# Smaller expert steps, more overflow blocks, gapped weight arrays and earlier weight loads in a hybrid decoder layer

### Which function is being tuned?

```python
h2 = rmsnorm(x, g_ffn)
# top-1 of 4 groups, then top-2 of that group's 8 experts: 2 of 32 for each token
for g in range(N_GROUPS):
    a = jnp.einsum('td,edf->tef', t, w_gate[g])     # D = 1024, F = 512
    u = jnp.einsum('td,edf->tef', t, w_up[g])
    hid = jax.nn.silu(a) * u * combine[:, g, :, None]
    out = out + jnp.einsum('tef,efd->td', hid, w_down[g])
x = x + out
gate = jax.nn.sigmoid(rmsnorm(x, g_ple) @ w_ple_gate)
x = x + gate * (p @ w_ple_proj)
return rmsnorm(x, g_final)
```

### What was edited?

Base steps have 160 rows (a block of 128 and one of 32), overflow steps one block of 128 rows, and there are 31 of them, one after each base step from the second on. The weights come in two arrays, gate and up in one and down in the other, in runs of 1,024 numbers with a gap of 32 behind each; direct loads and casts read the runs, the overflow's indirect loads read rows with their gaps. Overflow gate and up weights get two buffers; down weights keep one. The loads of experts 0 and 1 and the down weights of 2 are issued in the drain, those of 2 and 3 before the first gathers. The embedding's inputs and the tail's weights are asked for later in the list of steps.

```diff
-NOVF = 15
-OB = 256
+BASE = 160
+NOVF = 31
+OB = 128
+RUN = 1056
 for _E in range(NE):
     STEPS.append(("b", _E))
-    if _E >= 2 and _E % 2 == 0:
-        STEPS.append(("o", _E // 2 - 1))
+    if _E >= 1:
+        STEPS.append(("o", _E - 1))
 def step_blocks(s):
-    b0 = 2 * j if kind == "b" else 2 * NE + 2 * j
-    return b0, b0 + 1
+    return [(2 * j, P), (2 * j + 1, BASE - P)] if kind == "b" else [(2 * NE + j, P)]
...
-    wall_d = dt("wall", [NE, P, 12288], F32, kind="ExternalInput").ap()
+    wgu_d = dt("wgu", [NE, P, 8, RUN], F32, kind="ExternalInput").ap()
+    wdn_d = dt("wdn", [NE, P, 4, RUN], F32, kind="ExternalInput").ap()
+    wpart = lambda E, k: wgu_d[E, :, 4 * k:4 * k + 4, 0:1024] if k < 2 else wdn_d[E, :, :, 0:1024]
...
# gateup
+                    n = step_rows(s)
-                                ins = pe.matmul(bank(b)[:, q * 256:(q + 1) * 256], lhsT=w_[:, c, f * P:(f + 1) * P],
-                                                rhs=hTs[s % 2][:, c, :], start=(c == 0), stop=(c == 7))
+                                ins = pe.matmul(bank(b)[:, q * n:(q + 1) * n], lhsT=w_[:, c // 2, c % 2, f * P:(f + 1) * P],
+                                                rhs=hTs[s % 2][:, c, 0:n], start=(c == 0), stop=(c == 7))
# down
-                            ins = pe.matmul(bank(6 + dh), lhsT=hid[s % 2][:, fc, h * P:(h + 1) * P],
+                            ins = pe.matmul(bank(6 + dh)[0:n, :], lhsT=hid[s % 2][:, fc, h * P:h * P + n],
...
# cast_expert, load_gu, load_d
-                        pool.dma_start(out=wbf_d[E, :, sl], in_=wall_d[E, :, sl]).then_inc(*pcL[g].do(3 * m + k))
+                        pool.dma_start(out=wbf_d[E, :, sl].rearrange("p (j n) -> p j n", j=4), in_=wpart(E, k)).then_inc(*pcL[g].do(3 * m + k))
-                    pool.dma_start(out=wds[E % NWD], in_=wall_d[E, :, 8192:12288].rearrange("p (c d) -> p c d", c=4)).then_inc(*ld.do(n))
+                    pool.dma_start(out=wds[E % NWD], in_=wpart(E, 2)).then_inc(*ld.do(n))
# GpSimd, in the drain
+                    if s == 36:
+                        load_gu(0)
+                        load_d(0)
+                    if s == 38:
+                        load_gu(1)
+                    if s == 39:
+                        load_d(1)
+                    if s == 41:
+                        load_d(2)
...
+                def load_ovg(j):
+                    if j >= 2:
+                        pool.wait_ge(*e_u.at(2 * STEP_OF["o", j - 2] + 1))
+                    pool.indirect_dma_start(wovg[j % 2], None, wgur, bass.IndirectOffsetOnAxis(ap=oidx[:, j:j + 1], axis=0),
+                                            bounds_check=breg(NE * P - 1), oob_is_err=False).then_inc(*wovL[j % 2].do(j // 2))
+                def load_ovd(j):
                     if j >= 1:
-                        pool.wait_ge(*e_d.at(4 * STEP_OF["o", j - 1] + 3))
-                    pool.indirect_dma_start(wov, None, wallr, bass.IndirectOffsetOnAxis(ap=oidx[:, j:j + 1], axis=0),
+                        pool.wait_ge(*e_d.at(2 * HALF0[STEP_OF["o", j - 1] + 1] - 1))
+                    pool.indirect_dma_start(wovd, None, wdnr, bass.IndirectOffsetOnAxis(ap=oidx[:, j:j + 1], axis=0),
...
                 pool.wait_ge(*t_hb.at(31))
-                for E in range(2):
-                    load_gu(E)
-                    load_d(E)
-                load_d(2)
...
+                load_gu(2)
+                load_gu(3)
+                for i, w in enumerate(wovg + [wovd]):
+                    pool.memset(w.bitcast(F32), 0.0).then_inc(*e_zero.do(6 + i))
...
                 for i in range(4):
                     gather(i)
...
-                load_gu(2)
-                load_gu(3)
-                pool.memset(wov.bitcast(F32), 0.0).then_inc(*e_zero.do(4))
-                load_ov(0)
+                load_ovg(0)
+                load_ovg(1)
+                load_ovd(0)
                 for s in range(NS):
+                    if s > 0:
+                        k, j = STEPS[s - 1]
+                        if k == "o" and j + 2 < NOVF:
+                            load_ovg(j + 2)
                     if s + 4 < NS:
                         gather(s + 4)
                     if s > 0:
+                        if k == "o" and j + 1 < NOVF:
+                            load_ovd(j + 1)
                         scatter(s - 1)
-                        if k == "o" and j + 1 < NOVF:
-                            load_ov(j + 1)
...
-                    if 0 <= s - 5 < NT:
+                    if 0 <= s - 44 < NT:
-                    if s == 40:
+                    if s == 60:
                         pool.dma_start(out=Wpg, in_=wpg_d.rearrange("(c p) n -> p c n", p=P)).then_inc(*wpgL.do(0))
```

More of the change, by code:

```diff
@@ L23 @@
 CAP = 256
-NOVF = 15
-OB = 256
+BASE = 160
+NOVF = 31
+OB = 128
+NTH = 15
 TWO_PI = 6.283185307179586
@@ L28 @@
 GELU_S = 0.044715 ** 0.5
-NB = 2 * NE + 2 * NOVF
+NB = 2 * NE + NOVF
 NU = 32
@@ L34 @@
 NS = NE + NOVF
-RW = 51840
+RW = 53152
+RUN = 1056
 STEPS = []
@@ L46, in step_blocks, with step_rows, half_before @@
     kind, j = STEPS[s]
-    b0 = 2 * j if kind == "b" else 2 * NE + 2 * j
-    return b0, b0 + 1
+    return [(2 * j, P), (2 * j + 1, BASE - P)] if kind == "b" else [(2 * NE + j, P)]
+def step_rows(s):
+    return sum(n for _, n in step_blocks(s))
+HALF0 = [0]
+for _s in range(NS):
+    HALF0.append(HALF0[-1] + len(step_blocks(_s)))
+NH = HALF0[NS]
+def half_before(s, h):
+    return max([HALF0[t] + h for t in range(s) if len(step_blocks(t)) > h], default=-1)
 class Ev:
@@ L137, in build @@
     out_d = dt("out", [T_OWN, D], F32, kind="ExternalOutput").ap()
-    wallr = wall_d.rearrange("e p n -> (e p) n")
+    wgur, wdnr = [a.rearrange("e p j n -> (e p) (j n)") for a in (wgu_d, wdn_d)]
+    wpart = lambda E, k: wgu_d[E, :, 4 * k:4 * k + 4, 0:1024] if k < 2 else wdn_d[E, :, :, 0:1024]
     with ExitStack() as st:
@@ L227, in build @@
         wds = [Z(4096, BF16).rearrange("p (c d) -> p c d", c=4) for _ in range(NWD)]
-        Gb = [Z(2 * D, BF16).rearrange("p (h d) -> p h d", h=2) for _ in range(4)]
+        G0 = [Z(D, BF16) for _ in range(4)]
+        G1 = [Z(D, BF16) for _ in range(2)]
         assert Z.off <= zoneX, (Z.off, zoneX)
-        hTs = [Z(8 * 256, BF16).rearrange("p (c t) -> p c t", c=8) for _ in range(2)]
-        hid = [Z(4 * 256, BF16).rearrange("p (c t) -> p c t", c=4) for _ in range(2)]
-        sgs = [Z(512) for _ in range(2)]
+        hTs = [Z(8 * BASE, BF16).rearrange("p (c t) -> p c t", c=8) for _ in range(2)]
+        hid = [Z(4 * BASE, BF16).rearrange("p (c t) -> p c t", c=4) for _ in range(2)]
+        sgs = [Z(2 * BASE) for _ in range(2)]
         Yb = [Z(D) for _ in range(NY)]
[L234 to L237, removed]
+        wovg = [Z(8 * RUN, BF16) for _ in range(2)]
+        wovd = Z(4 * RUN, BF16)
+        wov_g, wov_u = [[w.rearrange("p (k j n) -> p k j n", k=2, j=4)[:, k, :, 0:1024].rearrange("p j (c f) -> p j c f", c=2) for w in wovg]
+                        for k in range(2)]
+        wov_d = wovd.rearrange("p (j n) -> p j n", j=4)[:, :, 0:1024]
         disp_off = Z.off
@@ L247, in build @@
         xt = [Rt[:, zone0 + 1024 * i:zone0 + 1024 * (i + 1)] for i in range(NT)]
-        wov_off = disp_off - 6144
+        wov_off = disp_off - 6 * RUN
         g_off = zone0 + 4 * 4096 + 3 * 2048
@@ L275, in build @@
         on512 = Z(32)
-        desc8 = Z(8); e256 = Z(32); thr = Z(7)
+        desc8 = Z(8); e256 = Z(32); thr = Z(NTH)
         nbk, End, adj = Z(32), Z(32), Z(32)
         cmpt = Z(NOVF * 32)
-        cmp1 = cmpt[:, 0:32 * 7].rearrange("p (e j) -> p e j", e=32)
+        cmp1 = cmpt[:, 0:32 * NTH].rearrange("p (e j) -> p e j", e=32)
         cmp2 = cmpt.rearrange("p (b e) -> p b e", b=NOVF)
@@ L330, in build, with gtile @@
         wdpL = [land(f"wdpL{i}") for i in range(NWD)]
+        def gtile(s, h):
+            return G0[s % 4] if h == 0 else G1[STEPS[s][1] % 2]
         def gu_land(E):
@@ L338, in d_land @@
             return (wdpL if E in PC else wdcL)[E % NWD], len(same)
-        wovL = land("wovL")
-        GL = [[land(f"GL{i}{h}") for h in range(2)] for i in range(4)]
+        wovL, wovdL = [land(f"wovL{i}") for i in range(2)], woutL.later(1)
+        GL0 = [land(f"GL0{i}") for i in range(4)]
+        GL1 = [land(f"GL1{i}") for i in range(2)]
         YS = [land(f"YS{i}") for i in range(NY)]
         zaL = [land(f"zaL{i}") for i in range(4)]
-        wpgL, wppL, gfinL = idL.later(1), woutL.later(1), colpL.later(1)
+        wpgL, wppL, gfinL = idL.later(1), idL.later(2), colpL.later(1)
         p16L = [wlxL.later(3), wlx2L.later(1), winL.later(2)]
@@ L455, in store @@
                     sp.dma_start(out=out_d[i * P:(i + 1) * P, :], in_=xt[i]).then_inc(*outS.do(i))
-                nblk = 2 * NS
+                nblk = NH
                 for i in range(NY):
@@ L745, in etrans @@
                 def etrans(s):
-                    for h in range(2):
-                        pe.wait_ge(*GL[s % 4][h].at(s // 4))
```

(133 more changed lines are left out.)

38 lines of the change are left out of this document (19 added, 19 removed).

### Where does the old version spend its time?

One profiled execution on the slowest core, in us unless ns is written; L12 is line 12 of the kernel. 1 busy time (PEld: TensorE's weight loads), 2 busy tenths in 40 slices (PEclk: granted clock), 3 DMA queues, 4 the chain that ended last, 5 costly groups with the idle time before them and its releaser, 6 DMA issues.

```text
span 1372.7 us, 25862 instructions; the slowest of 8 cores (1343.6 to 1372.7 us)
## 1 busy us (share of the span) xinstructions
PE 1062.9 (77%) x7783; PEld 703.5 (51%) x7882; DVE 694.6 (51%) x1231; ACT 675.4 (49%) x1105; POOL 591.9 (43%) x727
## 2 busy tenths in 40 slices
PE   2545567788888875827699999999997999484874
PEld 1212224444555553526477777777775777352332
DVE  2787678889989875563122222222221222025686
ACT  3776668888877772202233333333332333123674
POOL 6667664535452222105334445444443444111454
PEclk9656688889999987856899999999999999797997
DMA  9998999999888999296999999999999799937994
GB/s 200 193 137 138 147 142 134 140 145 138 130 179 123 137 135 200 104 163 118 236 204 232 236 229 238 232 236 235 224 197 240 191 227 218 234 124 267 272 289 154
DMA packets 75110, 258.09 MB, mean 188 GB/s; under 512 B 24025, under 2 KB 30937, under 8 KB 55648
## 3 DMA queue, kind: packets, MB, share of 16 engines
q0 software_dynamic: 48160, 142.47, 64.5%
q1 hardware_dynamic: 26816, 113.96, 25.8%
HBM read 432.78 MB, written 111.15 MB: 396 GB/s over the span
## 4 chain that ended last, share of the span: by engine, by line
PE 43%; DMA 17%; DVE 15%; issue 11%; ACT 7%; POOL 4%; DVEq 1%; another core or an unknown queue 1%; ACTq 0%; POOLq 0%; SPq 0%
PE ps L775 17%; DMA yscr<-sb_R 9%; PE ps L792 9%; PE ps L493 3%; DMA sb_R<-wall,sb_R 3%; DMA sb_R<-sb_R 3%; DVE sb_R L1182 3%; PE ps L753 2%; DVE sb_R L1278 2%; PE ps L838 2%; PE ps L657 1%; DMA sb_R<-wall 1%; POOL sb_R L1724 1%; DMA sb_R<-ident 1%; DVE sb_R L1178 1%
## 5 line engine op out<-in xcount | busy, mean ns | idle before, releaser
L775 PE MATMUL ps<-sb_R 128*128 128x256 bf16 x3008 | 354.3, 277 | 24.2 <-DMA sb_R<-wall,sb_R 20.3
L775 PEld LDWEIGHTS ps<-sb_R 128*128 128x128 bf16 x3008 | 297.1, 99 | 80.6 <-issue 26.0
L1884 POOL DMA_INDIRECT yscr<-sb_R x94 | 94.9, 1009 | 303.2 <-DVE sb_R L1641 291.2
L1633 DVE TENSOR_TENSOR sb_R<-sb_R,ps 128x512 bf16<-128x512 f32 x94 | 64.5, 688 | 281.7 <-PE ps L775 254.3
L792 PE MATMUL ps<-sb_R 128*128 128x512 bf16 x705 | 169.2, 380 | 24.8 <-DVE sb_R L1633 22.3
L1641 DVE COPY sb_R<-ps 128x512 f32<-128x512 f32 x94 | 65.0, 692 | 192.1 <-PE ps L792 107.8
L1075 ACT ACTIVATE sb_R<-ps 128x512 f32<-128x512 f32 x94 | 56.0, 598 | 195.0 <-PE ps L775 181.2
L1869 POOL DMA_INDIRECT sb_R<-h2scr,sb_R x94 | 97.4, 1036 | 72.4 <-DVE sb_R L1610 44.1
L1082 ACT COPY sb_R<-ps 128x512 f32<-128x512 f32 x94 | 55.8, 593 | 147.0 <-PE ps L792 92.5
L1069 ACT COPY sb_R<-ps 128x1024 bf16<-128x1024 bf16 x94 | 90.8, 1015 | 75.1 <-PE ps L753 70.3
L792 PEld LDWEIGHTS ps<-sb_R 128*128 128x128 bf16 x752 | 70.8, 97 | 93.2 <-issue 26.0
(11 more groups left out here) (250 smaller groups left out, 2021.9 us busy)
## 6 DMA issues: line engine op xcount, KB each, us to landing
sb_R<-wall POOLq DMA_DIRECT2D x57, 1024.0 KB
wbf<-wall POOLq DMA_DIRECT2D x39, 1024.0 KB, 25.2
sb_R<-wbf SPq DMA_DIRECT2D x39, 1024.0 KB
sb_R<-xin SPq DMA_DIRECT2D x48, 512.0 KB, 17.0
sb_R<-yscr SPq DMA_DIRECT2D x16, 1024.0 KB, 8.4
xscr<-sb_R SPq DMA_DIRECT2D x16, 512.0 KB, 3.3
sb_R<-xscr SPq DMA_DIRECT2D x16, 512.0 KB, 9.1
out<-sb_R SPq DMA_DIRECT2D x16, 512.0 KB, 6.1
```

The costliest lines, as they stand in the source:

```text
L775: ins = pe.matmul(bank(b)[:, q * 256:(q + 1) * 256], lhsT=w_[:, c, f * P:(f + 1) * P], rhs=hTs[s % 2][:, c, :], start=(c == 0), stop=(c == 7))
L1884: pool.indirect_dma_start(y_d, bass.IndirectOffsetOnAxis(ap=didx[:, blk:blk + 1], axis=0), Yb[k % NY], None, bounds_check=breg(2 * T_OWN - ...
```

### How long did it take before?

| what | before |
|---|---|
| time, median of 3 | 1378.01 us |
| profiled execution, its own time | 1374.24 us |
| its span (slowest core) | 1372.7 us |
| spans of the 8 cores | 1343.6 to 1372.7 us |
| TensorE (PE) busy | 1062.9 us, 77% |
| VectorE (DVE), ScalarE (ACT), GpSimd (POOL) busy | 694.6, 675.4, 591.9 us |
| DMA moved | 258.09 MB, mean 188 GB/s |
| chain that ended last | PE 43%, DMA 17%, DVE 15%, issue 11% |

### What happened to the run time?

New time over old: 1.0627, so slower.

The changed kernel takes 1463.81 us (median of 4 runs, 1461.43 to 1477.12), the kernel before 1378.22 us beside it: a ratio of 1.0627, 95% interval 1.0577 to 1.0677. It is slower by 86 us; 1320 us had been forecast. Ratios and their intervals leave out executions that ran slow as a whole on half of the chip; medians do not. The profiled execution spans 1459.8 us on its slowest core, and all cores are slower (1422.7 to 1459.8 us, before 1343.6 to 1372.7).

A forecast was written before the change was run, and what follows sets the result against it. DMA was taken to bound the expert stage: 119 MB at 230 GB/s after 640 us ends near 1155, about 20 of waits makes 1177, 60 us earlier; the tail loses perhaps 3. Forecast 1320 us, range 1280 to 1362.

The forecast's parts named there:

- Overflow blocks are nearly empty and fetch no weights; with 160 places most still will.: Expert stage: the queue's 142.47 MB is already accounted for, so most overflow blocks would fetch no weights at 160 places.
- Waits for scatters and single-buffered down weights in one ordered queue ... should cost about 20.: Expert stage: these waits and GpSimd's indirect DMAs add about 20 us, so the stage ends near 1177 us.
- TensorE's work falls by 58 us, to 485.: Expert stage: 32 base and 31 overflow steps make about 485 us, where 47 steps made 543.
- the sum had 15.3: TensorE's time in the expert stage, summed by step: 9.0 us for a 160-row step, 6.3 for an overflow step.
- DMA sets the end near 1155 us.: Expert stage: DMA needs about 515 us after 640, more than TensorE, and so sets the end near 1155 us.
- The sum had 119 MB at 230 GB/s: Expert stage's DMA: about 136 MB, some 7 MB moved ahead, the remaining 119 after 640 us taking about 515 us.
- The earlier requests: Asking for experts 0 to 2 in drain and dispatch moves some 7 MB ahead, where DMA was idle 22 per cent.
- The rival, that gapped runs make loads 20% dearer and the time 1392 us.: 60 MB of casting loads 20 per cent dearer through smaller packets: 74 us back, 1392 us; chance of slower overall 0.07.
- The tail loses 3 us.: After the expert stage: the 133 us tail loses perhaps 3 us because its weights are asked for later.

### Why was the prediction wrong?

The main cause: with 160 places an expert, three to five overflow blocks of every core are filled, and each brings an expert's weights a second time, 3.244 MB, through a stage whose DMA engines were already full (busy share 1.02 in the middle of the stage before). With these transfers left out and all else kept, the kernel took 1386.54 us in place of 1463.81, ratio to before 1.0030 in place of 1.0627: 6.0 points, more than nine tenths of the 6.3 lost. It goes by dose: the cores with three, four and five filled blocks got back 55, 72 and 81 us in the profiled executions, 16 to 18 us a block.

- **"Overflow blocks are nearly empty and fetch no weights; with 160 places most still will."** This step failed. That they were empty was read from the 142.47 MB of GpSimd's queue before, which holds for a limit of 256 places; for 160 no row of the trace says anything, and the spread of the experts' loads was assumed. The queue then carried 152.20 to 158.69 MB. "Most" was literally right, 26 of 31 stay empty on the slowest core, but five were dear, and as filled blocks come first in the list, all five fell into the first five overflow steps. There, from 641 to 838 us, the first base step and five pairs of a base and an overflow step took 197 us; at 14.6 us, which a pair without waits takes later, and some 9 for the base step they would have taken about 82. One pair needs two experts' weights, about 6.4 MB, and from 660 to 800 us the DMA engines moved 194 to 202 GB/s: an estimate of some 32 us a pair from the weights alone.

- **"Waits for scatters and single-buffered down weights in one ordered queue ... should cost about 20."** The mechanism was right, its size was not. An overflow block's down weights are asked for only after the block before has used the buffer, and stand behind base weights in GpSimd's queue; TensorE waited 163.3 us for them, and GpSimd, which issues in order, stood up to 40.82 us and asked for nothing else. A load that fetches nothing waits in the same line: with next to none of these bytes, 60.1 us of these waits remained, and leaving out the empty loads and their waits brought 1354.85 us in place of 1386.54, 32 us. At the end of the stage the last empty load, issued at 1307.18 us, had the tail's weights ahead of it (issued at 1302.96) and released the chain 20.49 us later. The Trainium skill, page "DMA: Bandwidth & Descriptors", section "Two DMAs through the same engine are not ordered", says that within one queue of one DMA engine descriptors start in order though they are pipelined; this trace agrees, with the 20.49 us beside the 23.6 us in which the load issued just ahead of it landed. A second buffer for the down weights, with all bytes kept, gave 1433.14 us beside 1373.67 of before, about 2 points less than the changed kernel, without an interval.

- **TensorE's work falls by 58 us, to 485.** This held: a pair of steps without waits takes 14.6 us where the sum had 15.3, 32 of them 467, where 47 steps of 11.55 make 543. (By the sum's own terms a 160-row step is 9.2 us and not 9.0, which adds 6 us to the 485 and decides nothing.) It bought little, as TensorE was not the limit: even with no overflow load at all it was busy 81 to 89 of each 100 us from 800 to 1200 us.

- **DMA sets the end near 1155 us.** That TensorE would not be the limit once steps are shorter was right, the sum was too low even without the filled blocks. With no overflow load at all the stage's last products start at 1211 us (before 1235), TensorE waits 71.9 us for gathers and the DMA share is 1.04 from 840 to 1200 us; the kernel gained 27 us (1354.85 beside 1382.34), not 58. The sum had 119 MB at 230 GB/s, 517 us; in that run the stage took 574 us at 218 GB/s, 125 MB, and bytes and rate have about half of the difference each. The sum's own terms leave some 124 MB and not 119: from 640 to 1240 us the kernel before moved 131.06 MB, less the 7 that were to move ahead. The earlier requests, counted as those 7 MB, brought 3.4 MB more between 560 and 640 us in the changed kernel (13.69 beside 10.28), and the engines were then full there. The 230 GB/s are those of the fullest windows; over the whole stage the kernel before moved 218 too. Whether bytes set this end, or the order of a queue in which gathers stand behind weights, no run separates.

- **The rival, that gapped runs make loads 20% dearer and the time 1392 us.** It foretold slower, for the wrong reason. Packets did rise, from 77,505 without gaps to 114,369, but removing the gaps gave ratios of 1.0608 beside 1.0627, 1.0091 beside 1.0030 with empty loads, and 0.9756 beside 0.9785 without overflow loads: no gain in any of three pairs. The loads did become dearer, by 12% of the queue's packet time for each MB between 100 and 500 us, but the time did not follow.

- **The tail loses 3 us.** From the last down products to the end it takes 129 us (1330.9 to 1459.8), before 138 (1234.6 to 1372.7). No run here tells why it is shorter.

The parts, each the step from one run to the next, add up: without any overflow load the kernel is 2.1 points faster than before; empty loads and their waits cost 2.4 points, the filled blocks' transfers 6.0, together 6.3 slower. The last two overlap, since a longer transfer lengthens the wait for the single buffer: the second buffer removed some 2 of their 8.4 points.

### What carries over to other kernels?

When a capacity is lowered, count what overflows at the new limit before pricing the steps: here a filled overflow block cost 16 to 18 us for its weights where its products took about 6, and where DMA is the limit a few such blocks outweigh all that smaller steps save. A buffer that is asked for only when its last use is done needs its whole time in the queue to fit between two uses; an empty transfer still waits for what stands ahead of it in an ordered queue (20.49 us for the last one here). Before a gain on one engine is booked, find the bytes that must pass in the stage and divide by the rate that the whole stage shows (218 GB/s here), not by that of its fullest windows (230).

### What was not expected of the hardware?

The share of time in which the DMA engines were busy did not follow the bytes that they carried: with a third fewer packets (77,505 against 114,369) it fell from about 0.98 to 0.94 in the same 200 us, at 212 to 220 GB/s with gaps and 208 to 223 without, and the time stayed. The share alone does not tell how much more the engines could have carried. Loads that cast float32 to bfloat16 filled the engines at a lower counted rate than the mixed traffic of the stage: from 560 to 640 us 171 GB/s at a full share, where 900 to 1000 us carried 220. The profile counts such a load by the bytes that it writes (1,024 KB for 128 x 4 x 1,024 weights, two bytes each), and its float32 source has twice as many; so this lower rate does not show that the engines moved less, and a sum that divides all counted MB by one rate, as the prediction's did, prices casting loads too low.
